# Expert weights in double slabs of 16 KB runs, silu behind the gate products, activation in two halves

## The diff under test

The fourteen places of the ring become seven double places of 16 KB in each partition. From the third pair on, one DMA loads both slabs of an expert that are neighbours in the contraction, with one run of 16 KB for each partition; the last pair's second half of gate and up, and its down weights, stay single. For this the rows of the weights are dealt to the partitions in another way (eight consecutive rows of gate and up to a partition, two consecutive rows of down), and the snapped tokens, g_ffn and the activation are rearranged to match. From the third pair on, the gate products of a half of the contraction stand ahead of the up products, silu is released by the last gate product, and the product, the transposes and the copy of the activation are made in two halves. The first gate products of the next pair no longer stand ahead of the activation, but for the first pair. One snap block moves from VectorE to ScalarE.

```diff
@@ -90,7 +90,7 @@
             return where.enter_context(nc.sbuf_tensor(name, shape, dt))
-        slot = [sb(f"slot{i}", [P, SLOT]) for i in range(SLOTS - LATE_SLOTS)]
+        twin = [sb(f"twin{i}", [P, 2 * SLOT]) for i in range((SLOTS - LATE_SLOTS) // 2)]
         xs = sb("xs", [P, TC, D])
         mixing = ExitStack()
         u = sb("u", [P, TC, D], f32, mixing)
...
@@ -142,7 +143,8 @@
         w_lo = sb("w_lo", [P, 2, HALF], f32r, early)
         mid = sb("mid", [P, 2, HEADS, HC * SEQ], f32, early)
         early.close()
-        slot += [sb(f"slot{i}", [P, SLOT]) for i in (12, 13)]
+        twin.append(sb("twin6", [P, 2 * SLOT]))
+        slot = [both[:, e * SLOT:(e + 1) * SLOT] for both in twin for e in range(2)]
         once = ExitStack()
         slot.append(sb("slot14", [P, SLOT], f32, once))
         once.close()
...
@@ -167,6 +169,15 @@
         gmix = cst[:, C_GMIX:C_GMIX + KK]
         ones, iota = cst[:, C_ONES:C_ONES + P], cst[:, C_IOTA:C_IOTA + CAP]
         index = cst[:, C_IDX:C_IDX + EXPERTS]
+        def snap_rows(m, b):
+            g, half = divmod(b, 2)
+            return m[:, :, g * 2 * KPB:(g + 1) * 2 * KPB, half * (P // 2):(half + 1) * (P // 2)]
+        def snap_from(t, b):
+            return xs[:, t, b * BLK:(b + 1) * BLK].rearrange("p (c k) -> p k c", k=2 * KPB)
         x2t = mid[:, 0].rearrange("p h n -> p (h n)").rearrange("p (b k n) -> p b k n", b=2, k=KPB)
         def snap_lo(t, kk):
...
@@ -265,10 +276,13 @@
         w_out_v = w_out.rearrange("(g k p) (b n) -> b g p k n", p=P, k=KPB, b=NB)
-        gate_v = w_gate.rearrange("(q e) (g p k) n -> q g e p (k n)", e=2, p=P, k=KPB)
-        up_v = w_up.rearrange("(q e) (g p k) n -> q g e p (k n)", e=2, p=P, k=KPB)
-        down_rows_v = w_down.rearrange("(q e) (c p) m -> q c e p m", e=2, p=P)
-        down_v = w_down.rearrange("(q e) (c p) (n m) -> q n c p e m", e=2, p=P, n=2)
+        gate_v = w_gate.rearrange("(q e) (g p h k) n -> q g h e p (k n)", e=2, p=P, h=2, k=KPB)
+        up_v = w_up.rearrange("(q e) (g p h k) n -> q g h e p (k n)", e=2, p=P, h=2, k=KPB)
+        gate_wide_v = w_gate.rearrange("(q e) (g p k) n -> q g e p (k n)", e=2, p=P, k=2 * KPB)
+        up_wide_v = w_up.rearrange("(q e) (g p k) n -> q g e p (k n)", e=2, p=P, k=2 * KPB)
+        down_rows_v = w_down.rearrange("(q e) (c p r) m -> q c r e p m", e=2, p=P, r=2)
+        down_wide_v = w_down.rearrange("(q e) (c p r) m -> q c e p (r m)", e=2, p=P, r=2)
+        down_v = w_down.rearrange("(q e) (c p r) (n m) -> q n c r p e m", e=2, p=P, r=2, n=2)
         HALVES = 2 * NB * NB
...
@@ -314,25 +332,50 @@
         RING = FIRST[:SLOTS - ONCE_SLOTS]
-        stream = []
-        for pair in range(PAIRS):
-            stream += [(pair, k) for k in range(2 * (pair % 2), DOWN)]
-            if pair % 2 == 0:
-                stream += [(pair + 1, 0), (pair + 1, 1)]
-            stream += [(pair, k) for k in range(DOWN, PAIR_SLABS)]
-        ONCE = {(0, DOWN - 1): SLOTS - 1, (0, PAIR_SLABS - 2): SLOTS - 2}
-        ring = [name for name in stream if name not in ONCE]
-        home = {name: RING[j % len(RING)] for j, name in enumerate(ring)}
-        home.update(ONCE)
-        turn_of = {name: j // len(RING) for j, name in enumerate(ring)}
-        turn_of.update({name: 0 for name in ONCE})
-        loads = ring[:len(RING)] + [(0, PAIR_SLABS - 2), (0, DOWN - 1)] + ring[len(RING):]
+        def wide_items(pair):
+            gate_up = [((pair, 8 * g + 2 * which + e), (pair, 8 * g + 4 + 2 * which + e))
+                       for g in range(2) for which in range(2) for e in range(2)]
+            down = [((pair, DOWN + 4 * c + e), (pair, DOWN + 4 * c + 2 + e)) for c in range(2) for e in range(2)]
+            return gate_up, down
+        def single(pair, ks):
+            return [((pair, k),) for k in ks]
+        stream = single(0, range(DOWN)) + single(1, (0, 1)) + single(0, range(DOWN, PAIR_SLABS)) + single(1, range(2, PAIR_SLABS))
+        for pair in range(2, PAIRS):
+            gate_up_items, down_items = wide_items(pair)
+            if pair < LAST:
+                stream += gate_up_items + down_items
+            else:
+                stream += gate_up_items[:4] + single(pair, (8, 9, 12, 13, 10, 11, 14, 15)) + single(pair, range(DOWN, PAIR_SLABS))
+        ONCE = {(0, DOWN - 3): SLOTS - 1, (0, PAIR_SLABS - 2): SLOTS - 2}
+        home, turn_of, needed, signalled = {}, {}, {}, [0] * SLOTS
+        ring, at = [], 0
+        for item in stream:
+            if item[0] in ONCE:
+                home[item[0]], turn_of[item[0]], needed[item[0]] = ONCE[item[0]], 0, 1
+                signalled[ONCE[item[0]]] = 1
+                continue
+            ring.append(item)
+            for i, name in enumerate(item):
+                home[name], turn_of[name] = RING[(at + i) % len(RING)], (at + i) // len(RING)
+            signalled[home[item[0]]] += 1
+            for name in item:
+                needed[name] = signalled[home[item[0]]]
+            if len(item) == 2:
+                assert at % 2 == 0 and home[item[1]] == home[item[0]] + 1
+            at += len(item)
+        signals_of = {name: home[item[0]] for item in stream for name in item}
+        loads = ring[:len(RING)] + [((0, PAIR_SLABS - 2),), ((0, DOWN - 3),)] + ring[len(RING):]
         spent = [list(home.values()).count(s) for s in range(SLOTS)]
-        assert len(set(stream)) == SLABS
-        gfin_slot = home[ring[-len(RING)]]
-        y_slot = [home[ring[1 + t - len(RING)]] for t in range(TC)]
+        assert len(home) == SLABS and at == SLABS - ONCE_SLOTS
+        gfin_slot = RING[at % len(RING)]
+        y_slot = [RING[(at + 1 + t) % len(RING)] for t in range(TC)]
         gfin = slot[gfin_slot]
         y = [slot[s] for s in y_slot]
...
@@ -358,6 +401,8 @@
                 sp.dma_start(cst[:, C_TRI:], consts[:, C_TRI:]).then_inc(small_in, 16)
                 sp.dma_start(gffn[:].rearrange("p (g k) -> p g k", k=KPB),
                              g_ffn.rearrange("(g p k) -> p g k", p=P, k=KPB)).then_inc(small_in, 16)
+                sp.dma_start(gffn_wide[:].rearrange("p (g k) -> p g k", k=2 * KPB),
+                             g_ffn.rearrange("(g p k) -> p g k", p=P, k=2 * KPB)).then_inc(small_in, 16)
                 with nc.allow_non_contiguous_dma(reason="eight scalars of a partition"):
                     sp.dma_start(pscale[:], pool_scale.rearrange("(c p) -> p c", p=P)).then_inc(small_in, 16)
                 for dst, w in ((group_w, w_group_router), (expert_w, w_expert_router)):
...
@@ -396,25 +441,38 @@
             def slab_source(pair, k, halves=False):
                 if k < DOWN:
-                    return (gate_v, up_v)[k % 4 // 2][bass.ds(pair, 1), k // 4, k % 2].rearrange("q p m -> p (q m)")
+                    return (gate_v, up_v)[k % 4 // 2][bass.ds(pair, 1), k // 8, k // 4 % 2, k % 2].rearrange("q p m -> p (q m)")
                 if halves:
-                    return down_v[bass.ds(pair, 1), (k - DOWN) // FC, k % FC].rearrange("q p e m -> p (q e) m")
-                return down_rows_v[bass.ds(pair, 1), (k - DOWN) // 2, k % 2].rearrange("q p m -> p (q m)")
+                    half, c = divmod(k - DOWN, FC)
+                    return down_v[bass.ds(pair, 1), half, c // 2, c % 2].rearrange("q p e m -> p (q e) m")
+                c, e = divmod(k - DOWN, 2)
+                return down_rows_v[bass.ds(pair, 1), c // 2, c % 2, e].rearrange("q p m -> p (q m)")
+            def wide_source(pair, k):
+                if k < DOWN:
+                    return (gate_wide_v, up_wide_v)[k % 4 // 2][bass.ds(pair, 1), k // 8, k % 2].rearrange("q p m -> p (q m)")
+                return down_wide_v[bass.ds(pair, 1), (k - DOWN) // 4, k % 2].rearrange("q p m -> p (q m)")
             def slab_place(s, halved):
                 return slot[s][:].rearrange("p (e m) -> p e m", e=2) if halved else slot[s][:]
-            for pair, k in loads:
+            for item in loads:
+                pair, k = item[0]
                 s, turn = home[pair, k], turn_of[pair, k]
                 if turn:
-                    sp.wait_ge(slot_free[s], turn)
+                    for name in item:
+                        sp.wait_ge(slot_free[home[name]], turn_of[name])
                 elif s < MIX_SLOTS:
                     sp.wait_ge(lo_ready, 2 * HALVES - 2 * (MIX_SLOTS - 1 - s))
                 elif s >= SLOTS - LATE_SLOTS:
                     sp.wait_ge(half_used, 2 * HALVES)
-                sp.dma_start(slab_place(s, pair == LAST and k >= DOWN),
-                             slab_source(pair, k, pair == LAST)).then_inc(slot_full[s], 16)
+                if len(item) == 2:
+                    sp.dma_start(twin[s // 2][:], wide_source(pair, k)).then_inc(slot_full[s], 16)
+                else:
+                    sp.dma_start(slab_place(s, pair == LAST and k >= DOWN),
+                                 slab_source(pair, k, pair == LAST)).then_inc(slot_full[s], 16)
             sp.wait_ge(rounds_ready, 1)
```

(105 more changed lines are left out.)

## The computation

```python
D_MODEL, SEQ, N_EXPERTS, EXPERT_FF = 2048, 256, 16, 512
h2 = _rmsnorm(x, g_ffn)
# combine: (256, 16), two nonzero weights in each row
a = jnp.einsum('nd,edf->nef', hf, w_gate)      # w_gate (16, 2048, 512)
v = jnp.einsum('nd,edf->nef', hf, w_up)        # w_up   (16, 2048, 512)
act = jax.nn.silu(a) * v * combine[:, :, None]
out = jnp.einsum('nef,efd->nd', act, w_down)   # w_down (16, 512, 2048)
y = _rmsnorm(x + out, g_final)
```

## Where the time went without the edit

| | |
|---|---|
| time, median of 3 runs | 699.36 us (699.23 to 701.95) |
| profiled execution, its own time | 700.58 us |
| its span | 698.8 us |
| PE busy | 649.3 us (93%) |
| DVE busy | 225.4 us (32%) |
| ACT busy | 143.4 us (21%) |
| HBM read | 242.01 MB |
| gate, up and down loads | 192 of 1024 KB, medians 22.3 to 23.6 us from issue to landing |
| chain that ended last | PE 72%, SPq 12%, DMA 9%, DVE 4% |

### Profiler output for the unedited kernel

How to read it: one execution, slowest core, us unless ns; L and a number is a source line. 1 busy time by engine, 2 the same in 40 slices (tenths; PEclk the granted TensorE clock), 3 DMA queues, 4 the chain that set the end, 5 groups by cost and what they waited for, 6 DMA issues and landing times.

```text
span 698.8 us, 7380 instructions
## 1 busy us (share of the span) xinstructions
PE 649.3 (93%) x3104; PEld 357.2 (51%) x3104; DVE 225.4 (32%) x373; ACT 143.4 (21%) x216; POOL 11.9 (2%) x12
## 2 busy tenths in 40 slices
PE   9999999999999999999999999999798899979792
PEld 8878889887778543333443334453232344323231
DVE  4554547355555521211331121241030133004024
ACT  4473435344443000100100000000010010000034
POOL 0000000001100000000000000000000000000002
PEclk9999999999999999999999999999999999999998
DMA  9999751155956799999999999999999999999993
GB/s 321 297 387 337 271 181 61 60 183 219 377 184 255 276 423 421 421 419 423 420 422 420 423 420 423 420 422 421 419 422 423 421 419 420 423 422 421 415 363 132
DMA packets 53541, 244.65 MB, mean 350 GB/s; under 512 B 6784, under 2 KB 9216, under 8 KB 29824
## 3 DMA queue, kind: packets, MB, share of 16 engines
q1 hardware_dynamic: 53360, 244.05, 87.5%
q10 hardware_dynamic: 144, 0.07, 0.1%
HBM read 242.01 MB, written 2.10 MB: 349 GB/s over the span
## 4 chain that ended last, share of the span: by engine, by line
PE 72%; SPq 12%; DMA 9%; DVE 4%; ACT 2%; issue 1%; ACTq 0%; DVEq 0%
PE bank L709 23%; SPq L416 12%; PE bank L736 9%; PE bank L477 8%; PE bank L479 8%; PE bank L478 8%; DMA slot<-in_w_up 4%; DMA slot<-in_w_down 4%; PE bank L672 2%; PE bank L754 2%; PE bank L762 2%; PE bank L674 2%; PE bank L763 1%; PE bank L564 1%; PE bank L573 1%
## 5 line engine op out<-in xcount | busy, mean ns | idle before, releaser
L709 PE MATMUL bank<-slot,picked 128*64 128x512 f32 x1024 | 230.1, 597 | 8.6 <-DMA slot<-in_w_up 4.8
L709 PEld LDWEIGHTS bank<-slot,picked 128*64 128x64 f32 x1024 | 71.0, 137 | 142.2 <-issue 139.3
L736 PE MATMUL bank<-slot,act_cols 128*64 128x512 f32 x448 | 99.4, 595 | 12.5 <-DMA slot<-in_w_down 9.8
L1216 DVE TENSOR_TENSOR w_lo<-slot,w_hi 128x1024 fp32r<-128x1024 f32 x63 | 79.7, 1266 | 83.7 <-ACT w_hi L942 83.4
L477 PE MATMUL bank<-w_hi,tr_hi 128*128 128x512 f32 x252 | 99.9, 397 | 1.2 <-DVE w_lo L1216 1.2
L479 PE MATMUL bank<-w_hi,tr_lo 128*128 128x512 f32 x252 | 98.7, 392 | 0.0
L478 PE MATMUL bank<-w_lo,tr_hi 128*128 128x512 f32 x252 | 98.5, 391 | 0.0
L942 ACT CAST w_hi<-slot 128x1024 fp32r<-128x1024 f32 x63 | 65.9, 1048 | 93.9 <-PE bank L479 91.7
L736 PEld LDWEIGHTS bank<-slot,act_cols 128*64 128x64 f32 x448 | 32.5, 137 | 74.7 <-issue 70.6
L1432 DVE TENSOR_TENSOR xs<-bank,xs 128x512 f32<-128x512 f32 x64 | 41.2, 685 | 74.3 <-PE bank L763 74.3
L477 PEld LDWEIGHTS bank<-w_hi,tr_hi 128*128 128x128 f32 x252 | 47.3, 188 | 16.1 <-DVE w_lo L1216 3.3
(11 more groups left out here) (152 smaller groups left out, 374.4 us busy)
## 6 DMA issues: line engine op xcount, KB each, us to landing
slot<-in_w_gate SPq DMA_DIRECT2D x64, 1024.0 KB, 22.4
slot<-in_w_up SPq DMA_DIRECT2D x64, 1024.0 KB, 23.6
slot<-in_w_down SPq DMA_DIRECT2D x64, 1024.0 KB, 22.3
slot<-in_w_out SPq DMA_DIRECT2D x16, 1024.0 KB, 5.1
slot<-in_w_in SPq DMA_DIRECT2D x15, 1024.0 KB, 11.4
xs<-in_x SPq DMA_DIRECT2D x4, 512.0 KB, 8.2
out_y<-slot SPq DMA_DIRECT2D x4, 512.0 KB, 4.4
slot<-in_pool_windows SPq DMA_DIRECT2D x1, 1024.0 KB, 10.5
```

The costliest lines, as they stand in the source:

```text
L709: last = nc.tensor.matmul(bank[which][e * CAP:(e + 1) * CAP, :], picked[:, kk, at:at + CAP], slot[slabs[e]][:, k * BLK:(k + 1) * BLK], sta ...
L736: last = nc.tensor.matmul(bank[2 + n][e * CAP:(e + 1) * CAP, :], act_cols[:, c, e * CAP:(e + 1) * CAP], slot[slabs[e]][:, n * BLK:(n + 1) ...
L1216: nc.vector.tensor_tensor(w_lo[:, h], slot[j % MIX_SLOTS][:, h * HALF:(h + 1) * HALF], w_hi[:, h].bitcast(f32), ALU.subtract).then_inc(lo_ ...
```

## Expected

The prediction took the weight stream (full DMA engines) to bound the expert stage: 699.4 us less 5.4 for longer runs and 1.6 for the shorter tail gives 692.4 us, range 688 to 698.

## Timing with the edit

Faster: a run takes 0.93% less time than it did.

The kernel after takes 693.58 us (692.6 to 694.23) against 699.36 us; the ratio is 0.9907, with a 95% interval of 0.9881 to 0.9934. In another job on one chip it took 693.72 us against 701.14 us, a ratio of 0.9899 (0.988 to 0.9919). The kernel before took 700.88, 701.14 and 701.16 us in the three jobs of the experiments, against 699.36 us here, so the gain lies between 5.8 and 7.4 us; the two ratios agree.

A forecast was written before the change was run, and what follows sets the result against it.

The forecast's parts named there:

- The bound: Expert stage: the weight stream bounds it, DMA full at 421 GB/s; work taken off TensorE buys nothing until the stream ends.
- The stream's term: Weight stream of the expert stage: 16 KB runs on 128 slabs (319 us) give 1.7%, saving 5.4 us.
- the low end of 9 ns: Weight stream: lower end of the 9 to 17 ns fixed cost per run, from lines through measured rates.
- The upper figure: Weight stream: 17 ns, upper end of the fixed cost per run, from lines through measured rates.
- The term of the last activation: Tail after the last up slab: silu behind the up products and the rest halved, about 1.6 us less.
- the sum: Whole kernel: 699.4 us less 5.4 (stream) and 1.6 (tail) gives 692.4 us.
- The way to the other side: Double places: stream runs dry once or twice a pair, 1 us lost in six pairs, 704 us; chance of slower 0.08.

## Review

### Why the prediction was nearly right

**The main cause.** The kernel became 5.8 us faster (699.36 to 693.58 us) above all because 128 of the 192 weight slabs come in runs of 16 KB in place of 8 KB (a run is what one partition reads from one unbroken stretch of HBM). With the loads kept at 2 MB and the runs put back to 8 KB the kernel took 698.06 us, 4.3 us more than the 693.72 us of the kernel after in another job; the kernel before took 701.16 and 701.14 us in these two jobs. From 300 to 600 us the traces of the kernel before and the kernel after read:

before:

```profile
300.00:600.00 300.00, 281.17 (x1346) 114.77 (x1344) 63.61 (x110) 17.60 (x30) 0.00 (x0) 1.00 1.01 421
```

after:

```profile
300.00:600.00 300.00, 282.56 (x1338) 117.38 (x1336) 64.52 (x115) 19.07 (x36) 0.00 (x0) 0.99 1.01 427
```

DMA share 1.01 in both, 421 and 427 GB/s; with runs of 8 KB again, in loads of 1 MB or of 2 MB, 421 GB/s. With 8 KB runs it makes no difference how the rows are dealt to the partitions: the kernel before reads a slab as one unbroken 1 MB, the variant with all slabs single skips every other 8 KB, and both move 421 GB/s. TensorE is busy for only 279 to 283 of the 300 us in all of them.

**The bound: right for the stage, not to its very end.** The prediction said that the stream of weights bounds the expert stage and that taking work off TensorE buys nothing before the stream is over. With each double slab filled by two loads of 8 KB runs TensorE paused for up to 2.9 us and the kernel took 698.69 us; with all slabs single its longest pause for a slab was 1.6 us and the kernel took 699.15 us. Less idle time of TensorE bought nothing while the stream moved 421 GB/s. In the kernel after, though, the products have no pause for a slab from 624.09 us on: in the last pair the quicker stream is no longer what they wait for.

**The stream's term: right in kind, a little too large.** The prediction put lines through the rates of 2, 4 and 8 KB runs, priced a run at 9 to 17 ns of fixed cost, took 1.7% for 16 KB runs and came to 5.4 us. The stream gained 1.4% (421 to 427 GB/s), which over the 134 MB of the double slabs is 134.2/0.421 - 134.2/0.427 = 4.5 us, in line with the 4.3 us of the run that put the short runs back. The price of a run was set too high: 8 KB runs at 421 GB/s are 311.3 ns for one of 16 engines, 16 KB runs at 427 GB/s are 613.9 ns, so joining two runs saved 8.7 ns (7 to 10 ns, as the rates are rounded to 1 GB/s). The line through the 4 KB and 8 KB runs, 161 and 311 ns, gives 11 ns, that through 2 and 8 KB gives 17 ns, that through 2 and 4 KB gives 20 ns; the low end of 9 ns follows from none of them, and that it lies so near the measured price is luck. The upper figure came from the 2 KB runs of the mixer, whose 362 GB/s stand in another stage, with other waits. The Trainium skill ("DMA: Bandwidth & Descriptors", section "Where 436 GB/s comes from") gives 435 GB/s as the ceiling of the ports into SBUF; no run here goes above 427 GB/s over 300 us, which agrees. The same section puts what HBM gives one core lower, at about 358 GB/s; the 421 to 427 GB/s measured here are above that, and the measurement decides. By the ceiling of 435 GB/s, as an estimate, at most 2% would be left for still longer runs.

**The term of the last activation: seen, but not cleanly priced.** The prediction took 1.6 us for silu behind the up products and the halved product, transposes and copy in the last pair. In the traces the step from the last up product to the first down product fell from 3.07 to 1.69 us, 1.4 us. With silu and the whole product put back, the step was 2.8 us and the time 694.76 us, 1.1 us above the kernel after, with intervals that overlap. Everything in the change except the double slabs was worth 1.2 us by the ratio (699.15 against 700.88 us, ratio 0.9983, 0.9971 to 0.9994) with all slabs single, and 0.43% with 2 MB loads of 8 KB runs (698.06 us, ratio 0.9957, 0.9941 to 0.9973); so it is 1 to 3 us, and how much of that is the last activation stays open.

**Not in the sum: the clock of TensorE.** In the kernel before, TensorE pauses after the last up product, and from 666 to 668 us, right at the start of the last down products, it is granted half its clock, 1.2 in place of 2.4 GHz:

```profile
666.00:668.00 2.00, 2.00 (x6) 0.58 (x7) 0.00 (x0) 1.27 (x2) 0.00 (x0) 0.50 1.05 412
```

Forty products there took 10.32 us; in the kernel after, with the shorter pause, they took 8.80 us. The sum had nothing for these 1.5 us. But the kernel after loses as much elsewhere. A double slab holds two slabs of one expert, and the first products need both experts, so TensorE, once it has caught up with the stream, has to wait until 4 MB have landed: 2.66 us ahead of the last pair. The sixteen products behind that gap took 5.35 us in place of 3.65, in both profiled executions of it. The first line is the kernel after; the second is the kernel with silu and the product of the activation as before, where the same gap did not bring the fall:

```profile
624.09 5.35 PE L767 MATMUL bank<-twin,picked 128*64 128x512 f32 x16 [2.66 <-issue]
...
623.62 3.65 PE L767 MATMUL bank<-twin,picked 128*64 128x512 f32 x16 [2.66 <-issue]
```

In that second execution the last up products ended at 657.02 us in place of 658.65 us, so the fall costs the chain up to 1.6 us at that point. What it costs the whole kernel is not shown: with the last pair's first eight slabs loaded singly there was no gap ahead of that pair and no fall behind it, yet the time stayed the same (694.43 us, ratio 0.9904 against 0.9907 and 0.9899 for the kernel after). TensorE then waited 1.36 us for up slabs and 1.55 us for a down slab, and those eight slabs came in the slower 8 KB runs.

**Small and not foreseen:** the first expert product starts at 230.91 in place of 231.61 us. The later variants have it at 230.68 to 231.24 us, so up to 0.9 us come from the part ahead of the experts, where one snap block (a rounding of the tokens that the gather reads) went from VectorE to ScalarE; what of the change makes it was not tested.

**The way to the other side did not come.** The prediction feared that double places, refilled only when both slabs are used, let the stream run dry once or twice a pair. The DMA share is 1.01 from 300 to 650 us. With runs of 8 KB the double places (698.69 us) are no slower than single ones (699.15 us). Two slabs of one expert in a place cost TensorE gaps and now and then its clock, but not the stream. With the same rows of both experts in a place of 2 MB (698.06 us) even the gaps are gone: none above 1.5 us in the expert products, and a clock of 1.00 from 300 to 600 us.

In total: 4.3 to 4.5 us from the run length and 1 to 3 us from the rest, against a predicted 5.4 and 1.6; 693.58 us against 692.4 us. The whole gain was 5.8 us in one job and 7.4 us in another (701.14 to 693.72 us), against a predicted 7.0.

### What to carry to other kernels

When the DMA engines are full (share 1.01) and TensorE is not the bound, look at the length of the runs: lay the contraction's rows out so that each partition reads one run as long as the buffers allow, and price it by the time that a run takes on one engine, from the nearest two sizes, as an upper figure (here 11 ns a run from 4 and 8 KB, where 16 KB runs then saved 8.7). Going from 8 to 16 KB was worth 1.4% of the stream here. Larger loads by themselves brought nothing (421 GB/s with 1 MB and with 2 MB). A coarser grain costs the consumer gaps when what it needs together lies in different loads; look at what the next product needs before you decide what shares a place. Keep all 128 partitions in every load.

### What the runs showed of the hardware

Two loads of 64 partitions each, one after the other, moved 221 GB/s, at a DMA share of 1.01, where one load of 128 partitions with the same 16 KB runs moved 427 GB/s; the kernel took 996.45 us. The Trainium skill ("SBUF — State Buffer", section "Door 1: The DMA port swizzle") says that the rate depends on how many of the 16 ports the partitions reach, and that bit 6 of the partition's number picks between the two of a cluster, so that 64 neighbouring partitions from 0 or from 64 reach eight. The halved rate agrees, and it shows that two such loads in one queue do not make up for each other. TensorE, busy for 170 of 300 us in that kernel, was granted 0.77 of its clock on average.

Pauses of TensorE were followed by half the clock (1.2 in place of 2.4 GHz) in some cases and not in others, and the length does not tell them apart. In the five traces of kernels whose double places hold two slabs of one expert, with all 128 partitions in each load, TensorE has twenty pauses of 2.0 to 3.0 us from 225 us on. Nine were followed by a clock of 0.50 to 0.82 for about 4 us, eleven by the full clock. Two lines of the kernel after; thirty-two products take 7.09 us at full clock and sixteen take 3.65 us:

```profile
436.60 8.78 PE L797 MATMUL bank<-twin,act_cols 128*64 128x512 f32 x32 [2.09 <-DMA twin<-in_w_down]
...
506.40 3.65 PE L767 MATMUL bank<-twin,picked 128*64 128x512 f32 x16 [2.66 <-issue]
```
